# Merge gates of two blocks moved ahead of output projections, and the last MLP block in two halves

**Profiler page.** One profiled execution on the slowest core, in us unless ns is written; L12 is line 12 of the kernel. 1 busy time (PEld: TensorE's weight loads), 2 busy tenths in 40 slices (PEclk: granted clock), 3 DMA queues, 4 the chain that ended last, 5 costly groups with the idle time before them and its releaser, 6 DMA issues.

```text
span 1088.2 us, 14329 instructions; the slowest of 8 cores (1081.0 to 1088.2 us)
## 1 busy us (share of the span) xinstructions
PE 996.0 (92%) x4892; PEld 449.4 (41%) x4892; DVE 537.7 (49%) x688; ACT 496.2 (46%) x672; POOL 161.0 (15%) x162
## 2 busy tenths in 40 slices
PE   2579998999999888797999999999999999999995
PEld 0234443444444333343444444444444444444442
DVE  5478635677888685555538752124212421233113
ACT  3366654988898897612444453103310331023101
POOL 4100200333553210107062001000000000000000
PEclk9588999999999999898999999999999999999998
DMA  9964202445545322295152999911020102001201
GB/s 222 176 188 155 40 5 36 71 75 74 74 61 85 45 36 38 43 193 197 40 193 39 208 211 149 204 42 78 1 78 1 49 30 78 1 12 66 79 1 77
DMA packets 21495, 93.81 MB, mean 86 GB/s; under 512 B 2481, under 2 KB 5169, under 8 KB 13874
## 3 DMA queue, kind: packets, MB, share of 16 engines
q0 software_dynamic: 12960, 45.09, 26.5%
q1 hardware_dynamic: 8466, 47.81, 12.3%
HBM read 121.20 MB, written 16.78 MB: 127 GB/s over the span
## 4 chain that ended last, share of the span: by engine, by line
PE 76%; DMA 7%; DVE 7%; issue 5%; ACT 2%; POOL 1%; DVEq 0%; SPq 0%; ACTq 0%; POOLq 0%
PE bank L597 20%; PE bank L582 20%; PE bank L503 5%; PE bank L557 4%; PE bank L484 4%; PE bank L406 4%; PE bank L527 3%; DMA wma<-wma 3%; PE bank L389 3%; PE bank L469 3%; DMA xp<-x 2%; PE bank L418 2%; PE bank L492 2%; PE bank L544 1%; PE bank L451 1%
## 5 line engine op out<-in xcount | busy, mean ns | idle before, releaser
L582 PE MATMUL bank<-hT,w_s 128*128 128x512 bf16 x1024 | 222.3, 379 | 0.0
L597 PE MATMUL bank<-hid,w_s 128*128 128x512 bf16 x1024 | 221.7, 379 | 0.0
L582 PEld LDWEIGHTS bank<-hT,w_s 128*128 128x128 bf16 x1024 | 100.2, 98 | 122.1 <-issue 2.3
L597 PEld LDWEIGHTS bank<-hid,w_s 128*128 128x128 bf16 x1024 | 100.2, 98 | 120.8
L868 ACT ACTIVATE hid<-bank 128x512 bf16<-128x512 f32 x128 | 76.3, 596 | 133.4 <-PE bank L582 133.3
L1201 DVE TENSOR_TENSOR hid<-hid 128x512 bf16<-128x512 bf16 x128 | 53.6, 425 | 141.7 <-ACT hid L868 141.7
L1405 POOL TENSOR_SCALAR dg<-identf_s,vecs 128x128 bf16<-128x128 f32 x32 | 70.8, 2223 | 28.4 <-PE bank L418 28.4
L557 PE MATMUL bank<-mg,wout_s 128*128 128x512 bf16 x256 | 59.1, 388 | 10.3 <-DVE xp L1176 9.1
L484 PE MATMUL bank<-hT,wg_s 128*128 128x512 bf16 x256 | 61.5, 386 | 5.5 <-ACT g2b L818 3.9
L527 PE MATMUL bank<-hT,wg_s 128*128 128x512 bf16 x256 | 59.2, 392 | 5.9 <-ACT g L834 5.9
L406 PE MATMUL bank<-hT,wx 128*128 128x512 bf16 x256 | 57.5, 379 | 0.0
(11 more groups left out here) (153 smaller groups left out, 1246.4 us busy)
## 6 DMA issues: line engine op xcount, KB each, us to landing
w_s<-w POOLq DMA_DIRECT2D x16, 1024.0 KB, 28.4
xb<-x SPq DMA_DIRECT2D x8, 1024.0 KB, 12.2
wmb_s<-wmb POOLq DMA_DIRECT2D x16, 512.0 KB, 7.4
xp<-x SPq DMA_DIRECT2D x8, 1024.0 KB, 9.0
x_scr<-xp SPq DMA_DIRECT2D x8, 1024.0 KB, 9.8
wma<-wma POOLq DMA_DIRECT2D x4, 1024.0 KB, 20.8
x2a<-x_scr SPq DMA_DIRECT2D x4, 1024.0 KB, 5.2
x2b<-x_scr SPq DMA_DIRECT2D x4, 1024.0 KB, 8.1
```

What stands on the lines that cost most here:

```text
L582: ins = e.matmul(banks[W1B[i % 4]][:], lhsT=w1[:, ff, k, :], rhs=hT[:, b, k, :], start=k == 0, stop=k == 7)
L597: ins = e.matmul(banks[W2B[i % 3]][:], lhsT=w2[:, j, f, :], rhs=hid[:, f, :], start=f == 0, stop=f == 31)
```

**Starting point.**

| what | value |
| --- | --- |
| median of 3 runs | 1089.4 us (1089.39 to 1090.36) |
| profiled execution: its time, and its span on the slowest core | 1089.77 us, 1088.2 us |
| spans of the 8 cores | 1081.0 to 1088.2 us |
| TensorE (PE) busy | 996.0 us, 92% of the span |
| VectorE (DVE), ScalarE (ACT), GpSimd (POOL) busy | 49%, 46%, 15% |
| TensorE's share of the chain that ended last | 76% |
| TensorE's waits from 440 us to the end | 9.1 us for the residual, 5.9 us for the gates' tanh, 2.6 us for the last sum of squares, 1.2 us for the merge |

**Reference program.**

```python
def branch_merge(y_lru, uy, uf, ug, w_lru_out, w_f_out, w_out):
    y_a = (y_lru * jax.nn.gelu(uy)) @ w_lru_out
    y_b = fourier_mix(uf) @ w_f_out
    g = jax.nn.sigmoid(ug)
    merged = g[..., :D_MODEL] * y_a + g[..., D_MODEL:] * y_b
    return merged @ w_out

def sq_relu_mlp(h, w1, w2):
    return jnp.square(jax.nn.relu(h @ w1)) @ w2
...
x = x + gt1 * branch_merge(y_lru_l, uy_l, uf_l, ug_l, w_lru_out[i], w_f_out[i], w_out[i])
x = x + gt2 * sq_relu_mlp(modulate(rms_norm(x, g_mlp[i]), sh2, sc2), w1[i], w2[i])
return rms_norm(x, g_final)
```

**Modification.** In TensorE's program the gates of block 2 go ahead of the output projection of block 0, and those of block 3 ahead of that of block 1. ScalarE's order follows: the gates of block 2 before the squares of block 0, those of block 3 among and after the modulation of block 0. The sum of squares of the blocks before (`sum2`) stands at the third column tile of `lru_out` in every block. The second MLP matrix of the last block is gone through twice: parts 3 and 4 are its first and last 256 tokens, each with its own residual, sum of squares, root, final scale and stores.

```diff
+PART = (slice(0, 512), slice(0, 512), slice(0, 512), slice(0, 256), slice(256, 512))
...
@@ sync: stores of the last block
+        for p in range(3, 5):
+            for i in range(4):
+                e.wait_ge(v_fin, 8 * p + 2 * (i + 1))
...
+                e.dma_start(out=out_d[3][:, 2 * i:2 * i + 2, PART[p]], in_=xx[:, j:j + 2, PART[p]]).then_inc(done, 16)
@@ tensor
         def lru_out(b):
...
-                if b > 0 and dc == (2 if b == 3 else 0):
+                if b > 0 and dc == 2:
                     sum2(b - 1)
...
-        def down(b, j):
+        def down(p, j):
...
-                ins = e.matmul(banks[W2B[i % 3]][:], lhsT=w2[:, j, f, :], rhs=hid[:, f, :], start=f == 0, stop=f == 31)
+                ins = e.matmul(banks[W2B[i % 3]][:, 0:cs.stop - cs.start], lhsT=w2[:, j, f, :], rhs=hid[:, f, cs],
+                               start=f == 0, stop=f == 31)
...
-            e.matmul(banks[7][:], lhsT=ones[:], rhs=acc3[:], start=True, stop=True).then_inc(pe_s3, 1)
+            e.matmul(banks[7][:, 0:cs.stop - cs.start], lhsT=ones[:], rhs=acc3[:, cs], start=True, stop=True).then_inc(pe_s3, 1)
...
         lru_out(0)
+        gate1(2, range(8))
         out_proj(0)
-        gate1(2, range(8))
         lru_out(1)
+        gate1(3, range(8))
         out_proj(1)
-        gate1(3, range(8))
         lru_out(2)
...
-        sum3(3)
+        for j in range(8):
+            down(4, j)
+            if j == 1:
+                sum3(3)
+        sum3(4)
@@ scalar
+        gate1(2, range(8))
         for b in range(3):
             squares2(b)
-            if b < 2:
-                gate1(b + 2, range(8))
             norm2(b)
             for k in range(8):
                 modulate2(b, k)
+                if b == 0 and k >= 5:
+                    gate1(3, (k - 5,))
+            if b == 0:
+                gate1(3, range(3, 8))
...
+        for j in range(8):
+            square3(4, j)
+            if j == 1:
+                root3(3)
+        root3(4)
@@ vector
-        final(3)
+        for j in range(8):
+            residual2(4, j)
+            if 2 <= j < 6:
+                final(3, (2 * j - 4, 2 * j - 3))
+        final(4, range(8))
```

More of the change, by code:

```diff
@@ L218, in build_program @@
     d_out = [sem("d_out%d" % i) for i in range(4)]
+    d_last = [sem("d_last%d" % i) for i in range(4)]
     d_pos2 = sem("d_pos2")
@@ L347, in sp_prog @@
             e.dma_start(out=x2b[:], in_=x1_d[b][:, 4:8, :]).then_inc(d_x1r[1], 16)
[L348 to L352, removed]
+        for p in range(3, 5):
+            for i in range(4):
+                e.wait_ge(v_fin, 8 * p + 2 * (i + 1))
+                xx = x2a[3] if i < 2 else x2b
+                j = 2 * (i % 2)
+                done = d_out[i] if p == 3 else d_last[i]
+                e.dma_start(out=out_d[3][:, 2 * i:2 * i + 2, PART[p]], in_=xx[:, j:j + 2, PART[p]]).then_inc(done, 16)
         for i in range(4):
             e.wait_ge(d_out[i], 64)
+            e.wait_ge(d_last[i], 16)
     def pe_prog(e):
@@ L583, in up @@
             ins.then_inc(pe_1, 1)
-        def down(b, j):
-            i = 8 * b + j
-            if b == 0:
+        def down(p, j):
+            i = 8 * p + j
+            cs = PART[p]
+            if p == 0:
                 e.wait_ge(d_w2[j], 16)
@@ L594, in down, with sum3 @@
             for f in range(32):
-                if j == 0:
-                    e.wait_ge(v_1, 32 * b + (FORD.index(f) if b == 0 else f) + 1)
-                ins = e.matmul(banks[W2B[i % 3]][:], lhsT=w2[:, j, f, :], rhs=hid[:, f, :], start=f == 0, stop=f == 31)
+                if j == 0 and p < 4:
+                    e.wait_ge(v_1, 32 * p + (FORD.index(f) if p == 0 else f) + 1)
+                ins = e.matmul(banks[W2B[i % 3]][:, 0:cs.stop - cs.start], lhsT=w2[:, j, f, :], rhs=hid[:, f, cs],
+                               start=f == 0, stop=f == 31)
             ins.then_inc(pe_2, 1)
-        def sum3(b):
-            if b == 0:
+        def sum3(p):
+            cs = PART[p]
+            if p == 0:
                 e.wait_ge(a_rt2, 4)
             else:
-                e.wait_ge(a_rt3, b)
-            e.wait_ge(v_acc3, 7 * (b + 1))
-            e.matmul(banks[7][:], lhsT=ones[:], rhs=acc3[:], start=True, stop=True).then_inc(pe_s3, 1)
+                e.wait_ge(a_rt3, p)
+            e.wait_ge(v_acc3, 7 * (p + 1))
+            e.matmul(banks[7][:, 0:cs.stop - cs.start], lhsT=ones[:], rhs=acc3[:, cs], start=True, stop=True).then_inc(pe_s3, 1)
         e.wait_ge(v_ones, 1)
@@ L868, in relu, with square3, root3 @@
             e.activation(out=hid[:, ff, :], in_=banks[W1B[i % 4]][:], func=AF.Relu).then_inc(a_1, 1)
[L870 to L888, removed]
+        def square3(p, j):
+            cs = PART[p]
+            xx = x2a[min(p, 3)] if j < 4 else x2b
+            e.wait_ge(v_2, 8 * p + j + 1)
+            if j == 0:
+                if p > 0:
+                    e.wait_ge(pe_s3, min(p, 3))
+                e.activation(out=acc3[:, cs], in_=xx[:, j % 4, cs], func=AF.Square).then_inc(a_sq3, 1)
+            else:
+                if j == 1 and 0 < p < 4:
+                    e.wait_ge(v_fin, 8 * p)
+                if j > 1:
+                    e.wait_ge(v_acc3, 7 * p + j - 1)
+                e.activation(out=sq3[:, cs], in_=xx[:, j % 4, cs], func=AF.Square).then_inc(a_sq3, 1)
+        def root3(p):
+            cs = PART[p]
+            e.wait_ge(pe_s3, p + 1)
+            e.activation(out=sq3[:, cs], in_=banks[7][:, 0:cs.stop - cs.start], func=AF.Ln, scale=1.0 / D,
                          bias=hv[:, EPSC:EPSC + 1]).then_inc(a_rt3, 1)
-            e.wait_ge(a_rt3, b + 1)
-            e.activation(out=sq3[:], in_=sq3[:], func=AF.Exp, scale=-0.5).then_inc(a_rs3, 1)
+            e.wait_ge(a_rt3, p + 1)
+            e.activation(out=sq3[:, cs], in_=sq3[:, cs], func=AF.Exp, scale=-0.5).then_inc(a_rs3, 1)
         e.wait_ge(d_vec, 16)
@@ L1004, in act_prog @@
                     root3(b - 1)
-            squares3(b)
-        root3(3)
+            for j in range(8):
+                square3(b, j)
+        for j in range(8):
[3 more added lines that the diff above has]
+        root3(4)
     def rev(t):
@@ L1201, in square_up, with add3 @@
             e.tensor_tensor(out=hid[:, ff, :], in0=hid[:, ff, :], in1=hid[:, ff, :], op=ALU.mult).then_inc(v_1, 1)
-        def add3(b, j):
-            i = 7 * b + j - 1
-            e.wait_ge(a_sq3, 8 * b + j + 1)
+        def add3(p, j):
+            cs = PART[p]
+            i = 7 * p + j - 1
+            e.wait_ge(a_sq3, 8 * p + j + 1)
             if i > 0:
                 e.wait_ge(v_acc3, i)
-            e.tensor_tensor(out=acc3[:], in0=acc3[:], in1=sq3[:], op=ALU.add).then_inc(v_acc3, 1)
@@ L1210, in residual2 @@
[L1210 to L1227, removed]
+            e.tensor_tensor(out=acc3[:, cs], in0=acc3[:, cs], in1=sq3[:, cs], op=ALU.add).then_inc(v_acc3, 1)
+        def residual2(p, j):
+            cs = PART[p]
+            i = 8 * p + j
+            xx = x2a[min(p, 3)] if j < 4 else x2b
+            e.wait_ge(pe_2, i + 1)
+            if j % 4 == 0 and p < 4:
+                e.wait_ge(d_x1r[j // 4], 16 * (p + 1))
+            e.scalar_tensor_tensor(out=xx[:, j % 4, cs], in0=banks[W2B[i % 3]][:, 0:cs.stop - cs.start],
+                                   scalar=modL[:, 40 + j:41 + j], in1=xx[:, j % 4, cs], op0=ALU.mult,
+                                   op1=ALU.add).then_inc(v_2, 1)
+            if j > 0:
+                add3(p, j)
@@ L1229, in vec_prog, with final @@
+        def final(p, js):
+            cs = PART[p]
+            e.wait_ge(a_rs3, p + 1)
+            for j in js:
+                xx = x2a[min(p, 3)] if j < 4 else x2b
+                e.scalar_tensor_tensor(out=xx[:, j % 4, cs], in0=xx[:, j % 4, cs], scalar=vecs[:, V_GF + j:V_GF + j + 1],
+                                       in1=sq3[:, cs], op0=ALU.mult, op1=ALU.mult).then_inc(v_fin, 1)
         e.memset(ones[:], 1.0).then_inc(v_ones, 1)
@@ L1352, in vec_prog @@
                 if b > 0 and f == 5:
-                    final(b - 1)
-            residual2(b)
-        final(3)
+                    final(b - 1, range(8))
+            for j in range(8):
+                residual2(b, j)
+        for j in range(8):
+            residual2(4, j)
+            if 2 <= j < 6:
+                final(3, (2 * j - 4, 2 * j - 3))
+        final(4, range(8))
     def pool_prog(e):
```

**After the run.** The edit hardly moved the run time (-0.36%).

The changed kernel takes 0.9964 of the time before (95% interval 0.9953 to 0.9975): 1085.5 us by that ratio on 1089.4 us, or 3.9 us less; 13.9 us less had been forecast. The profiled execution took 1084.9 us, its span on the slowest core (now core 5) is 1083.4 us.

The account below looks back on a forecast made before the run. TensorE was taken to bound both stretches touched. From 1089.4 us, 10 us less in the merge stage and 3.9 us less at the end gave 1075.5 us, range 1072 to 1081.

Parts of the forecast that it names:

- the sum of the merge stage: Merge stage, around the projections of blocks 0 and 1: covered waits and regained clock were counted as 10 us less.
- the 6.4 us: In front of block 0's output projection: TensorE's 6.4 us pause for the residual goes, covered by the gates of block 2.
- the tail: Behind the last matmul: the 13.8 us chain gets 4.5 us shorter, less 0.6 us of added TensorE work, so 3.9 us.
- The 2 us of it that were to come back: After block 0's pause: granted clock 0.84, 48 matmuls in 12.49 us against 10.52 us; 2 us go with the pause.
- ScalarE's mixed order: Merge stage: ScalarE's new mixture of gates and modulation may cost some of the gain at block 1; no size given.
- The strongest way to slower: Last block's second weight pass: if doubled loads did not hide, some 50 us more, about 1125 us; slower overall given 0.03.

**Why the prediction failed in the merge stage and held at the end.**

At the time of 1089.4 us before, 1075.5 us were forecast: 10 us less in the merge stage, 3.9 us less at the end. Measured were 1085.5 us, 3.9 us less; with the end alone changed the kernel took 4.0 us less, so nothing is left of the 10 us.

**Main cause.** GpSimd adds the position embedding to each block's x before its residual, and it does so when a load has landed. In the kernel before, the add for block 3 fell mostly on a stretch in which TensorE computed gates and VectorE was idle. The change took the gates out of that stretch. The load of that x is issued behind the stores of block 1's residual, so the add now fell 11 us behind the start of `lru_out` of block 2, onto VectorE's merges and normalisations; a normalisation of 0.68 us became up to 1.75 us, and TensorE waited for VectorE at the projection of block 2 (on the slowest core 2.28 and 2.19 us, where the projection of block 3, with no add beside it, had 0.39 and 0.86 us). With this one add left out the changed kernel took 0.9899 of the time before in place of 0.9964, 7.1 us less; with the same add put under the same merges in the kernel before, that kernel took 1.0051, 5.6 us more; with its load issued earlier in the changed kernel, and nothing left out, it took 0.9894, 1077.9 us.

A second collision came on top on cores 3 and 5, the two slowest of the profiled execution. In the residual of block 0 one of VectorE's adds of squares, 0.68 us elsewhere, took 3.64 and 4.86 us beside GpSimd's adds for blocks 0 and 1, and TensorE waited 1.84 and 3.06 us inside the projection of block 0. With all four adds left out the changed kernel took 1075.6 us; that is 2.8 us less than with the one for block 3 left out, about as much as the intervals allow for noise.

**The step that failed** was the sum of the merge stage. TensorE waited 6.4 us in front of the output projection of block 0; gates put ahead of it were to cover that wait: "So the 6.4 us go, and 2 us of clock with them ... I count 10 us here". The 6.4 us did go. What failed was to add up the waits that the cover removes, and to leave all other waits as they stood. TensorE's waits in the stage sum to 10.7 us before (6.38 + 0.39 + 0.99 + 0.39 + 0.40 + 0.86 + 0.40 + 0.86) and 10.8 us after (3.06 + 1.98 + 2.28 + 2.19 + 0.39 + 0.86), each on its slowest core. The 10 us are a fair size where nothing collides: with GpSimd's adds left out of both kernels the change was worth 11.9 us, of which 3 to 4 us are the tail, so 8 to 9 us.

**The clock.** The 2 us of it that were to come back came back in one place and went in others. After the pause of 6.4 us before, TensorE's granted clock stood at half (0.50, the level of 1.2 GHz, from 498 to 501 us), and 48 matmuls took 12.49 us in place of 10.52 us. In the changed kernel, on the slowest core, it fell to 0.50 behind the wait for the gates of block 3 (48 matmuls in 12.21 us in place of 10.52 us) and behind the wait at the projection of block 2 (nine matmuls in 3.49 us in place of 2.10 us): 3.1 us in all. The second of these belongs to the collision: with the add for block 3 left out, the granted clock was 1.00 on all cores around that projection. The first is not tied to the adds, and not to the wait alone: on core 4 of the same execution the same wait of 1.98 us left the clock at 1.00, and with all adds left out every core had this wait (1.9 to 2.1 us) at a clock of 1.00. What decides it is open; it is worth some 1.7 us on a core.

**ScalarE's mixed order** of gates and modulation was named as a possible cost of the change. It costs 2.0 us: the first tanh for block 3 stands behind a modulation and a table load of 1.28 us. This wait is there in all kernels with the new order, with or without the adds, and is part of why 8 to 9 us came without the adds, and not 10. It was not tried apart.

**The tail**, the work behind the last matmul of the last block, now done in two halves, was forecast at 3.9 us: 4.5 us of shorter chain, less 0.6 us of TensorE. In the traces it is 4.2 us (13.8 to 9.6 us) less 1.1 us, so 3.1 us; the second pass over the weights costs 0.110 us per matmul of 256 columns, as a row of eight such matmuls in the kernel before had shown (0.109 us). With the tail alone changed, the kernel took 4.0 us less (ratio 0.9963, 0.9949 to 0.9977); that this is so near 3.9 us is in part luck, as the interval is 1.5 us to either side. The strongest way to slower, weight loads that do not hide, did not come.

The trace of before held the sign of the collision. There, too, VectorE's adds of squares in the residual of block 0 averaged 1.22 us under GpSimd's adds, where those of block 2, with no add of GpSimd beside them, took 0.68 us. Asking what else starts relative to the stretch that is moved, and which engine's idle time that stretch had been, would have found the collision.

The Trainium skill's page "SBUF — State Buffer", section "Who interferes with whom", states that a VectorE instruction with two SBUF inputs contends with a GpSimd instruction that reads SBUF, and that one with at most one SBUF input, outside the two-port modes, does not. The traces agree: the adds and normalisations (two SBUF inputs) stretch, while the residual's instruction (one input from PSUM) stays at 0.75 us under the same GpSimd adds.

**What to carry to other kernels.**

When work of one engine is moved to cover a wait, list what other engines did beside it where it stood: its old place may have been the idle time in which a helper engine did no harm. GpSimd work on SBUF tiles is placed by when its input lands; when a change shifts that moment, look at which VectorE instructions with two SBUF inputs it will meet, and move the load that starts it. A helper far from the critical path (GpSimd was busy 15% of the span) can still set the end through the engine it slows.

**What the runs showed of the hardware that was not expected.**

The two engines do not always share evenly. On core 4 of the changed kernel, VectorE's adds beside GpSimd's took 1.64 and then 1.10 us each; on cores 5 and 3 one add took 4.86 and 3.64 us and ended within 0.6 us of the end of GpSimd's whole row of 16 adds (1.1 us each), so it sat through several of them. Which cores were hit changed from run to run: in the kernel without the add for block 3 it was cores 0, 3 and 4, with waits of 1.8 to 3.0 us in the projection of block 0. GpSimd is slowed too: eight adds take 8.9 us by themselves and 11.5 us against the normalisations.

The same waits did not always cost the same clock. In the kernel with the load for block 3 issued earlier, cores 4 and 5 had the same waits in the merge stage (4.5 us in all, 1.98 us of it for the gates of block 3), but from 530 to 550 us the granted clock was 1.00 on core 4 and 0.91 on core 5, and the stage took 146.0 and 147.7 us. The runs do not show why.
